# Hybrid decoder step on eight cores: cleared multiplies at the start, early lower-bound sigmoids, and another order of the first decays, addings and gates

## The edit

TensorE (lines 579 to 601): VectorE clears one row block of `ff` at the start; TensorE multiplies that cleared tile by itself, in f32, five times before the first piece and twice after the first half of it. The product for the lower bounds moves from behind the first two pieces to behind the first one. ScalarE loads the sigmoid table at the start; both lower-bound sigmoids move from `gates(0)` into piece 2 of the ramp, and the table of exp and ln is loaded behind the ramp. VectorE's difference for `lb_t` moves to piece 2 as well. Then orders: `x_square(3)` and `x_rstd(1)` go behind the first decays on ScalarE, and `x_rstd(1)`, `rows_low(1)` behind the first keys on VectorE; `decays(2)` goes ahead of a weight's high part and of the squares of the memory rows; one `summed_up` goes between the two operations of `factors(1)`, others move by a place. In the own rows, the first weight pair of zg goes ahead of the sample's level products, and VectorE scales zg ahead of the four multiplies for `qe_scaled`.

```diff
 # TensorE
+            def busy(n):
+                for _ in range(n):
+                    nc.tensor.matmul(ps[:, 5, :], ff[:, 0, 0:P], ff[:, 0, :], start=True, stop=True)
+            pe.wait_ge(S("held_kept"), 1)
+            busy(5)
             for p in range(2):
                 pe.wait_ge(S(f"half_lo{p}"), 2)
                 opened(0, (2 * p,))
                 opened(1, (2 * p,))
+                if p == 0:
+                    busy(2)
...
                 opened(2, (2 * p, 2 * p + 1))
-            pe.wait_ge(S("early_in"), 5 * 16)
-            nc.tensor.matmul(ps[:, 3, :], signs, lbp_rows, start=True, stop=True).then_inc(S("lb_args"), 1)
+                if p == 0:
+                    pe.wait_ge(S("early_in"), 5 * 16)
+                    nc.tensor.matmul(ps[:, 3, :], signs, lbp_rows, start=True, stop=True).then_inc(S("lb_args"), 1)
...
-            pe.wait_ge(S("held_kept"), 1)
+            pe.wait_ge(S("held_kept"), 2)
...
+            pe.wait_ge(*made("zu"))
+            features("zg", 0, a_hi, a_lo, part=range(1))
             pe.wait_ge(S("variance_ready"), 3)
...
-            pe.wait_ge(*made("zu"))
-            features("zg", 0, a_hi, a_lo, part=range(2))
+            features("zg", 0, a_hi, a_lo, part=range(1, 2))
 # ScalarE
-            tables(EXP)
+            tables(SIG)
...
+                if p == 2:
+                    act.wait_ge(S("lb_args"), 2)
+                    nc.scalar.activation(lb_row[:], ps[:, 3, :], ACT.Sigmoid)
+                    nc.scalar.activation(lb_t[:], lb_t[:], ACT.Sigmoid).then_inc(S("lb_ready"), 1)
                 act.wait_ge(S(f"rows_in{p}"), 16)
                 nc.scalar.copy(third_hi[:, k, :], third_raw[:, k, :]).then_inc(S("ramp_high"), 1)
+            tables(EXP)
...
-                    nc.scalar.activation(lb_row[:], ps[:, 3, :], ACT.Sigmoid)
-                    nc.scalar.activation(lb_t[:], lb_t[:], ACT.Sigmoid).then_inc(S("lb_ready"), 1)
...
             x_square(2)
-            x_square(3)
-            x_rstd(1)
             decays(0)
             keys_high(0)
+            x_square(3)
             decays(1)
             keys_high(1)
+            x_rstd(1)
             x_high(5)
             gates(1)
...
             feed(FIRST["ck0"] + 2)
+            decays(2)
+            feed(FIRST["ck0"] + 3)
+            keys_high(2)
             act.wait_ge(S("mem_lo"), KD)
             nc.scalar.activation(mem_raw, mem_raw, ACT.Square).then_inc(S("squared"), 1)
-            feed(FIRST["ck0"] + 3)
-            decays(2)
-            keys_high(2)
 # VectorE
+            nc.vector.memset(ff[:, 0, :], 0.0).then_inc(S("held_kept"), 1)
             for p in range(4):
+                if p == 2:
+                    dve.wait_ge(S("early_in"), 5 * 16)
+                    nc.vector.tensor_tensor(lb_t[:], lbp_t[:, 0, :], lbp_t[:, 1, :], ALU.subtract).then_inc(S("lb_args"), 1)
...
 def factors(j), between the multiply and the add:
+                if j == 1:
+                    summed_up(0, range(1, 2))
...
             rows_low(0)
+            keys(0)
             rows_low(1)
+            keys(1)
             x_rstd(1)
-            keys(0)
-            keys(1)
...
             factors(1)
+            summed_up(0, range(2, 3))
             mem_low(0)
-            summed_up(0, range(1, 3))
             logarithms(1)
...
             factors(2)
-            summed_up(1, range(0, 1))
+            summed_up(1, range(0, 2))
             logarithms(2)
-            summed_up(1, range(1, 2))
+            summed_up(1, range(2, 3))
             x_low(6)
-            summed_up(1, range(2, 3))
...
+            scaled(gate[:], 0, "w_used", used("zg")[1], "made")
             for h in range(H):
                 m = nc.vector.tensor_scalar(qe[:, h, P:OWN], qe[:, h, P:OWN], e_last[:, h, 0:1], None, ALU.mult)
             m.then_inc(S("qe_scaled"), 1)
-            scaled(gate[:], 0, "w_used", used("zg")[1], "made")
```

More of the change, by code:

```diff
@@ L1425, in _ @@
                                         ALU.subtract).then_inc(S("ramp_lo"), 1)
-            dve.wait_ge(S("early_in"), 5 * 16)
-            nc.vector.tensor_tensor(lb_t[:], lbp_t[:, 0, :], lbp_t[:, 1, :], ALU.subtract).then_inc(S("lb_args"), 1)
             nc.vector.tensor_copy(later[:], tri)
```

## The program it belongs to

```python
z = rmsnorm(x, g_mix) @ w_in                 # parts zq, zf, zi, zg, zu, zv
f = lb + (1.0 - lb) * sigmoid(zf)            # lb: lower bound, a sigmoid of a difference of two rows
logf = log(f)
k = (1.0 - lb) * sigmoid(-zf)
b = cumsum(logf)                             # inside a chunk
k_dec = k * exp(b_last - b)                  # "decays"
S = exp(b_last) * S + k_dec.T @ v
o = rmsnorm(o, hg_norm_g) * sigmoid(zg)      # "gate"
o_cm = gelu(zu) * (tril(W_s) @ layernorm(gelu(zv)) + b_s)
mk = rmsnorm(mem, g_mem) @ w_ck              # memory keys, values likewise
```

## Where the time went without the edit

| | us |
|---|---|
| median of 3 runs (range) | 626.44 (626.21 to 626.67) |
| the profiled execution, its own time | 624.49 |
| its span on the slowest core (core 4) | 622.7 |
| spans of the eight cores | 618.5 to 622.7 |
| TensorE busy on core 4 | 600.9 (96%) |
| VectorE, ScalarE busy | 416.4 (67%), 350.0 (56%) |

### Its profile

How to read it: one execution, slowest core, us unless ns; L and a number is a source line. 1 busy time by engine, 2 the same in 40 slices (tenths; PEclk the granted TensorE clock), 3 DMA queues, 4 the chain that set the end, 5 groups by cost and what they waited for, 6 DMA issues and landing times.

```text
span 622.7 us, 10765 instructions; the slowest of 8 cores (618.5 to 622.7 us)
## 1 busy us (share of the span) xinstructions
PE 600.9 (96%) x4534; PEld 553.4 (89%) x4534; DVE 416.4 (67%) x584; ACT 350.0 (56%) x482; POOL 17.4 (3%) x34
## 2 busy tenths in 40 slices
PE   3999999999999999999999999999999999999994
PEld 2777978887888899999999988899999999999994
DVE  2578796559788436899898894348657566443456
ACT  3878766346967528847856645336555555333331
POOL 1030000000000001100000000000000000000000
PEclk9999999999999999999899999999999999999998
DMA  7682612084030614383274653634654654655511
GB/s 180 234 265 97 196 61 109 34 261 196 19 136 0 203 35 136 115 279 102 69 270 158 242 177 136 202 115 138 206 185 154 215 174 171 216 190 176 194 38 68
DMA packets 29567, 95.76 MB, mean 154 GB/s; under 512 B 3612, under 2 KB 7742, under 8 KB 28752
## 3 DMA queue, kind: packets, MB, share of 16 engines
q1 hardware_dynamic: 27616, 88.13, 42.6%
q0 software_dynamic: 1904, 6.95, 3.4%
HBM read 91.38 MB, written 3.69 MB: 153 GB/s over the span
## 4 chain that ended last, share of the span: by engine, by line
PE 79%; DVE 10%; ACT 5%; DMA 3%; issue 2%; SPq 0%; DVEq 0%; ACTq 0%
PE ps L411 69%; DMA xr<-in_x_pre_t 2%; DVE w_lo L1371 2%; DMA xr<-in_x_ramp 1%; PE ps L670 1%; PE ps L885 1%; PE ps L838 1%; ACT w_hi L948 1%; ACT L932 1%; DVE lvl L1634 1%; DVE lvl L1635 1%; DVE kf L1451 1%; ACT kf L1040 1%; DVE kf L1454 1%; DVE a_lo L1492 0%
## 5 line engine op out<-in xcount | busy, mean ns | idle before, releaser
L1374 DVE TENSOR_TENSOR w_lo<-w_raw,w_hi 128x1024 fp32r<-128x1024 f32 x104 | 124.6, 1221 | 80.7 <-ACT w_hi L951 80.6
L951 ACT CAST w_hi<-w_raw 128x1024 fp32r<-128x1024 f32 x104 | 106.9, 1048 | 85.9 <-PE ps L411 85.9
L411 PE MATMUL ps<-a_lo,w_hi 128*128 128x260 f32 (+1 forms) x544 | 154.5, 284 | 0.4 <-DVE v_t L1593 0.4
L411 PE MATMUL ps<-a_hi,w_lo 128*128 128x260 f32 (+1 forms) x544 | 153.4, 282 | 0.5 <-issue 0.5
L411 PE MATMUL ps<-a_hi,w_hi 128*128 128x260 f32 (+1 forms) x544 | 153.6, 282 | 0.0
L411 PEld LDWEIGHTS ps<-a_lo,w_hi 128*128 128x128 f32 x544 | 102.2, 188 | 0.9 <-DVE v_t L1593 0.5
L411 PEld LDWEIGHTS ps<-a_hi,w_hi 128*128 128x128 f32 x544 | 102.4, 188 | 0.6 <-issue 0.6
L411 PEld LDWEIGHTS ps<-a_hi,w_lo 128*128 128x128 f32 x544 | 102.4, 188 | 0.2
L411 PE MATMUL ps<-h_lo,w_hi 128*128 128x260 f32 x256 | 72.3, 282 | 0.0
L411 PE MATMUL ps<-h_hi,w_hi 128*128 128x260 f32 x256 | 72.3, 282 | 0.0
L411 PE MATMUL ps<-h_hi,w_lo 128*128 128x260 f32 x256 | 72.2, 282 | 0.0
(11 more groups left out here) (329 smaller groups left out, 1061.3 us busy)
## 6 DMA issues: line engine op xcount, KB each, us to landing
w_raw<-in_w_all SPq DMA_DIRECT2D x126, 512.0 KB, 4.3
raw_rows<-in_x_pre SPq DMA_DIRECT2D x14, 512.0 KB, 4.9
xr<-in_x_pre_t SPq DMA_DIRECT2D x10, 512.0 KB, 7.4
raw_rows<-in_w_i SPq DMA_DIRECT2D x1, 2048.0 KB, 11.7
x<-in_x_own_t SPq DMA_DIRECT2D x1, 1040.0 KB, 12.3
w_raw<-in_w_all SPq DMA_DIRECT2D x4, 256.0 KB, 6.7
x<-in_mem_t SPq DMA_DIRECT2D x1, 1024.0 KB, 9.0
out_mk<-x POOLq DMA_DIRECT2D x2, 512.0 KB, 3.5
```

The lines of the kernel that those rows point to most:

```text
L411: m = nc.tensor.matmul(out, l, r, start=first and i == 0, stop=last and i == 2, skip_group_check=True)
L951: m = nc.scalar.copy(hi, w_raw[:, n % RAW])
L1374: m = nc.vector.tensor_tensor(lo, raw, hi.bitcast(F32), ALU.subtract)
```

## Timing with the edit

Run time went down by 0.53%.

The changed kernel takes 0.9947 of the time before (95% interval 0.9934 to 0.9961): a median of 623.21 us over five runs where the kernel before has 626.44. One of the five took 639.93 us in the slow state, in which cores of one die or of both are granted a lower clock; such runs are left out of every ratio here. On a second chip (experiment 5), where all cores of both kernels were granted only 0.92 to 0.96 of TensorE's full clock over a run, the ratio is 0.9979 (0.9962 to 0.9996). The gain is there both times, 0.2 to 0.5%.

A forecast was written before the change was run, and what follows sets the result against it. TensorE, busy 96% of the slowest core's span, was taken as the bound, so only its standstills and slow stretches could give time. Gains 0.1 + 1.65 + 0.35 + 0.4 = 2.5 us made 623.9 us, range 621.8 to 626.0.

The forecast's parts named there:

- the likeliest case: The prediction's own forecast for the whole kernel: gain 2.5 us, median 623.9, chance 0.55.
- Cleared multiplies and ramp: TensorE at the start: five multiplies end at 8.5, clock rises, up to 1.9 us earlier behind piece 1.
- Rival E: Ramp: multiplying zeros raises the clock late or never, so all behind is 6.3 us late; 630.2, chance 0.08.
- Sigmoids and tables: ScalarE, ramp and gates(0): sigmoids (0.71) hidden in piece 2, exp table load 1.28 without drain, s1 0.25 earlier.
- s1: End of the last sigmoid of gates(0), 30.86 on core 4 before; forecast about 30.6.
- First decays and s2: First pairs: decays 2.2 us earlier, norm behind keys, TensorE stands still about 1.7; s2 49.4, gain 0.1.
- s2: End of the last sigmoid of gates(1), 49.48 on core 4 before; forecast 49.4.
- the 0.1: Gain forecast up to s2, with nothing of the ramp's lead of 1.9 us surviving it.
- Second pair: From s2 to the projection at 88.77: fewer TensorE waits, projection reached at 87.1, gain 1.65 us.
- Own rows: Near 280 and 303 us: earlier zg pair gains 0.35, earlier gate scaling 0.4.
- suffix(12): Second of chunk 12's two suffix products; from there to TensorE's end a change of -0.75 us was forecast.
- D: Rival: new standstill of 1.7 us ahead of s2 lets the clock fall; gain 0.65, 625.8, chance 0.09.

The follow-up runs named there:

- experiment 5: The changed kernel unaltered, run again on another chip with a lower clock; 0.9979 of the kernel before.
- experiment 12: Changed kernel with both lower-bound sigmoids back in gates(0) and one table load less on ScalarE; 0.9954 of the kernel before.
- experiment 11: Changed kernel with the first decays in the old order, squares and second norm ahead of them; 0.9951 of the kernel before.
- experiment 1: Changed kernel without its seven cleared multiplies; 0.9976 of the kernel before.
- experiment 3: Changed kernel with the second pair's work (addings, decays(2)) in the old order; 0.9987 of the kernel before.
- experiment 4: Changed kernel with zg's first pair back behind the sample products and the gate scaled behind qe's multiplies; 1.0032 of the kernel before.
- experiment 2: Kernel before with only the seven cleared multiplies added; 1.0042 of the kernel before.
- experiment 8: Changed kernel with only zg's first pair back behind the sample products, the gate's scaling left as changed; 1.0011 of the kernel before.
- experiment 7: Kernel before with seven multiplies of 4 columns instead of 512 added; 1.0040 of the kernel before.

## Review

### Why the prediction came out as it did

The time was forecast at 623.9 and is 623.2, by the likeliest case. Its steps did not all hold.

*Cleared multiplies and ramp:* right in the mechanism, with products 0.23 apart behind the five and the lower bounds' product done at 15.5, well ahead of ScalarE's third copy. That the five end at 8.54 (forecast 8.5) is in part luck: on core 4 three of them ran at the low level, not two, but each multiply was cheaper than priced, 1.7 us at the low level and 0.86 at the high one (0.85 and 0.43 a record). Rival E is out.

*Sigmoids and tables:* right in the load, 0.3 short in s1. The load at 21.84 took 1.28 and the square starts 0.02 behind it. s1 is 30.94, 0.08 later than before, where the forecast had it 0.25 earlier (30.6): ScalarE reads the sum of the first square (24.11, 0.19 us) ahead of the second, which starts at 24.43 and not at 24.10, and the sum had left that step out. By the drain of 1.38 us that the Trainium skill puts beside each load ("ScalarE: Activation LUTs", section "What ACT_TABLE_LOAD costs") that square would, as an estimate, have started at 24.5; the trace shows none, so the measurement decides. Experiment 12, with one load less, has s1 earlier by no more than the runs scatter.

*First decays and s2:* right in place and size on core 4 (standstill 1.46, forecast 1.7; s2 49.76, forecast 49.4), but the 0.1 was the difference of two terms that were not priced apart. In the old order s2 hangs on s1: 18.5 to 18.6 us behind it on all cores. In the new one it hangs on the suffix product of chunk 0: 11.6 us behind the start of its second half, on all eight cores. On cores 0, 3, 4 and 7 that product starts as soon as logf is split, which makes s2 18.8 to 18.9 behind s1; on the others TensorE comes to it later, and s2 is up to 20.1 behind s1. So the new order costs 0.4 to 1.2 us at the median (experiment 11, against experiment 12 and the changed kernel), and the multiplies bring back 1.0 to 1.6 (experiment 1). What the step left out is that they bring most to the cores whose ramp ended last. The forecast followed core 4 alone, and the time is that of the slowest of eight: their s2 lay 3.8 us apart, and lies 0.8 apart in the changed kernel's profile, 1.9 to 2.2 in those of experiments 3, 4 and 12.

*Second pair:* right. 1.59 us on the middle core (1.65 forecast), taken back by experiment 3. The projection is at 87.44, 0.34 later than forecast, as s2 is. The place was right in part: TensorE waits ahead of the copy for the rows' low part, and then for the copy.

*Own rows:* wrong. The step had 0.35 + 0.4, and suffix(12) to the end went from 413.98 to 413.95. Both waits went as forecast; what failed is the sum's silent assumption that the time after a removed wait is TensorE's to use. Where nothing disturbs it, the sums of the squares start 113.4 us behind the first suffix product of chunk 12 in either order, as ScalarE hands over the squares then, and the wait there grew from 0.35 to 0.73. That wait could be read before: on cores 0, 1, 3 and 5 it was 0.31 to 0.35; core 4, which the forecast followed, came there late and had none. On most cores the unnamed wait at the 1849th record is added to this, 0.3 us on the middle core before and 0.9 after, and half a microsecond of it stood among core 4's waits; the half-rate stretch near 303 us of the earlier trace rows is on four cores before and on three after. By these stalls the reordering was needed: with the multiplies, and without zg's pair and the gate in their new places, the kernel is slower than before (experiments 2 and 4), with the low clock behind the stalls; without zg's pair alone it is level with it (experiment 8). A rival of this kind, slower through a shifted program, was not among those weighed; D had the clock's fall, but at the standstill ahead of s2, where no core shows it.

What the Trainium skill says of it ("Runtime: NRT & Kernel Launch", section "Instruction fetch mechanics"): the sequencer brings its program in blocks of 16 KiB, 256 instructions, by a DMA queue of its own, and crossing into a block is mostly hidden. The page of the profile agrees on the size (36 packets, 0.59 MB). At the other packets of the changed kernel no core has an unnamed wait over 0.2 us, so mostly hidden is right; at this one it isn't: up to 3.05 us (experiment 7).

So the total was near in part by luck, as two misses work against each other: 0.75 too much at the end, and the late cores' share of the ramp too little. That they make up the whole isn't shown: 1.59 and the 1.16 of the latest core are 2.75 of the 3.2 us that were timed. Nor is the latest s2 all that counts: before, core 1 had it (50.92), but core 4 was the slowest, by its longer end.

### What to carry to other kernels

Count an unnamed wait ("issue") of TensorE by its place in the program: if it stays at the same record when instructions are added ahead, look at the packets of the instruction queue, and expect every added instruction to move work across that place. Before you count a removed wait as time, look at where the engine next meets another one: here it gained 0.4 us and waited 0.4 us longer there. When a chain's end hangs on one instruction in one order and on another in the next, price each order with and without the companion edit, on the slowest and the fastest core: the sum of edits isn't the sum of their single effects.

### What the runs showed of the hardware that was not expected

- Between the landing of the 16 KiB packet of the instruction queue and the first product of the block lie 1.1 to 1.6 us, on all 81 cores that stood there; on none of the 112 is it less.
- Fourteen further product records of hardly any work cost 2.6 us, by a stall that ends at 284 to 289 us (experiment 7).
- The clock fell behind that stall, not behind the standstill of 1.46 us at 49.8: there TensorE came from products 0.23 us apart, at 282 from small ones: 128 records of the levels and the sample's, in the changed order with 24 records of zg's pair between them. In experiment 4 the granted clock was still 1.00 from 279 to 280 us while TensorE did nothing, and 0.50 when its products came back.
